# A decoder layer whose weights stream through SBUF: another order of the stream, unsplit query columns, nine full places in front

**Trace summary.** The page is one execution under the profiler, slowest core; times in us unless marked ns, Lnnn a source line. Parts: engine busy times, 40 slices in busy tenths (PEclk is TensorE's granted clock), DMA queues, the critical chain, the costliest instruction groups (busy, mean ns, idle before and its releaser), DMA issues.

```text
span 628.6 us, 5855 instructions; the slowest of 8 cores (625.0 to 628.6 us)
## 1 busy us (share of the span) xinstructions
PE 544.3 (87%) x2510; PEld 276.7 (44%) x2510; DVE 160.0 (25%) x221; ACT 125.6 (20%) x166; POOL 28.1 (4%) x25
## 2 busy tenths in 40 slices
PE   8899999999999999999999998877666666666663
PEld 7577776779986534343333333222212222221221
DVE  2677579869452104000000000000000000000004
ACT  3656555254354300100101000000000000000100
POOL 0001100023600010000000000000000000000000
PEclk9999999999999997888878888899999999999997
DMA  8999998896899999999999999999999999999991
GB/s 247 339 331 343 337 334 286 248 325 214 271 293 341 344 345 345 333 332 344 343 340 347 329 333 345 346 342 348 324 346 345 339 346 332 342 346 343 338 340 61
DMA packets 29658, 201.56 MB, mean 321 GB/s; under 512 B 3320, under 2 KB 3320, under 8 KB 7104
## 3 DMA queue, kind: packets, MB, share of 16 engines
q1 hardware_dynamic: 29232, 199.41, 93.9%
q0 software_dynamic: 400, 1.78, 0.8%
HBM read 200.65 MB, written 0.52 MB: 320 GB/s over the span
## 4 chain that ended last, share of the span: by engine, by line
PE 54%; DMA 43%; DVE 2%; SPq 1%; issue 0%; ACT 0%; DVEq 0%; ACTq 0%
DMA raw_late<-in_weights 27%; PE psum L654 21%; DMA raw<-in_weights 6%; DMA raw_last<-in_weights 5%; DMA raw_mix<-in_weights 3%; PE psum L596 3%; PE psum L598 3%; PE psum L597 3%; PE psum L711 2%; PE psum L713 2%; PE psum L712 2%; PE psum L633 2%; PE psum L1037 2%; DMA acc<-in_x_own 2%; PE psum L634 2%; PE psum L646 2%
## 5 line engine op out<-in xcount | busy, mean ns | idle before, releaser
L1507 DVE COPY evac<-psum 128x512 f32<-128x512 f32 x11 | 7.6, 692 | 306.8 <-PE psum L654 306.8
L654 PE MATMUL psum<-raw,x 128*64 128x512 f32 x224 | 58.8, 650 | 15.6 <-DMA raw<-in_weights 15.6
L1263 ACT COPY evac<-psum 128x512 f32<-128x512 f32 x11 | 6.4, 586 | 289.9 <-PE psum L654 289.9
L1090 ACT CAST w_hi<-raw 128x2048 fp32r<-128x2048 f32 (+3 forms) x29 | 50.9, 1764 | 56.6 <-PE psum L598 18.5
L502 DVE TENSOR_TENSOR raw_low<-raw,w_hi 128x2048 fp32r<-128x2048 f32 (+3 forms) x26 | 55.3, 2132 | 23.0 <-ACT w_hi L1090 23.0
L654 PE MATMUL psum<-raw_late,x 128*64 128x512 f32 x184 | 47.7, 647 | 9.9 <-DMA raw_late<-in_weights 9.9
L654 PE MATMUL psum<-raw_last,x 128*64 128x512 f32 x152 | 40.8, 666 | 9.9 <-DMA raw_last<-in_weights 9.9
L654 PEld LDWEIGHTS psum<-raw,x 128*64 128x64 f32 x224 | 15.7, 145 | 53.3 <-issue 33.6
L654 PE MATMUL psum<-raw,hidden 128*64 128x512 f32 x112 | 29.2, 646 | 5.9 <-DMA raw<-in_weights 5.9
L654 PE MATMUL psum<-raw_late,hidden 128*64 128x512 f32 x104 | 29.3, 690 | 4.9 <-DMA raw_late<-in_weights 4.9
L1037 PEld LDWEIGHTS psum<-table,evac 128*128 128x128 f32 x176 | 23.2, 206 | 20.9 <-issue 19.0
(11 more groups left out here) (234 smaller groups left out, 681.6 us busy)
## 6 DMA issues: line engine op xcount, KB each, us to landing
raw<-in_weights SPq DMA_DIRECT2D x74, 1024.0 KB, 31.9
raw_late<-in_weights SPq DMA_DIRECT2D x42, 1024.0 KB, 33.2
raw_last<-in_weights SPq DMA_DIRECT2D x32, 1024.0 KB, 33.1
raw_high<-in_weights SPq DMA_DIRECT2D x18, 1024.0 KB, 33.3
raw_early<-in_weights SPq DMA_DIRECT2D x7, 1024.0 KB, 31.9
raw<-in_x SPq DMA_DIRECT2D x6, 512.0 KB, 13.8
raw_spare<-in_weights SPq DMA_DIRECT2D x3, 1024.0 KB, 14.7
raw_early<-in_weights SPq DMA_DIRECT2D x3, 768.0 KB, 11.2
```

The lines of the kernel that those rows point to most:

```text
L654: return nc.tensor.matmul(psum[side * OWN:(side + 1) * OWN, bank, :], rows, weights, start=start, stop=stop, tile_position=(0, side * OWN))
L1090: nc.scalar.copy(parts_of(at)[0], raw_of(at)).then_inc(hi_done, 1)
```

**Starting point.**

| what | value |
|---|---|
| time, median of 3 runs | 630.81 us (630.78 to 630.92) |
| time of the profiled execution | 630.41 us |
| its span (core 3; the other cores 625.0 to 628.1) | 628.6 us |
| TensorE busy | 544.3 us (87%) |
| VectorE, ScalarE, GpSimd busy | 160.0, 125.6, 28.1 us |
| moved by DMA | 201.56 MB, mean 321 GB/s |
| share of the chain that ended last | TensorE 54%, DMA 43%, VectorE 2% |

**Reference program.**

```python
(u_pool, c_a, c_g, d_q, d_k, d_v, i_q, i_k, i_w,
 n_q, n_ck, n_cv, n_sk, n_sv, n_wk, n_wv, n_g) = jnp.split(x @ w_in[l], IN_OFFSETS, axis=-1)
y_pool = _pool_mixer(u_pool, pool_w[l], pool_scale[l])
y_conv = _conv_module(c_a, c_g, ...)            # GLU, causal depthwise conv (31), LayerNorm, swish, pointwise
y_dsa = _dsa_attention(d_q, d_k, d_v, i_q, i_k, i_w, slopes_dsa)
#   logits = einsum(iq, ik); score = einsum(relu(logits), iw); top 128 keys of each query; softmax over them
y_nsa = _nsa_attention(n_q, n_ck, n_cv, ...)    # compressed blocks, selected blocks, window
mix = jnp.concatenate([y_pool, y_conv, y_dsa, y_nsa], axis=-1)
x = _layernorm(DN_ALPHA * x + mix @ w_out[l], ln1_g[l], ln1_b[l])
gate, up = jnp.split(x @ w_gate_up[l], 2, axis=-1)
x = _layernorm(DN_ALPHA * x + (jax.nn.silu(gate) * up) @ w_down[l], ln2_g[l], ln2_b[l])
```

**Change tried.** The stream now brings the pieces of convolution, indexer query, pool, queries and compressed blocks first, then the four of keys, then those of values. The three kinds of query pieces are no longer split: they go through the same routine as "gate" and "up", with x's two halves added to one float32 tile of 64 columns. The front has nine places of full size (before: eight, and one for the smaller pieces). The first x and weights pieces are halved. The indexer's sum over heads goes to GpSimd, and TensorE makes one product of it in place of four. Keys and values use two of the three places of w_hi, so that the third opens for the stream after the last pool piece. The rows of the first LayerNorm are loaded after "dq" 3, ahead of acc.

```diff
-for _i in range(4):
-    STREAM += [("x", 0), ("cka", 0), ("ckb", 0), ("x", 1)] if _i == 0 else \
-        [("x", 2 * _i), ("ck", _i), ("x", 2 * _i + 1)]
-    STREAM += [("cg", _i), ("ca", _i)] + ([("iq", _i)] if _i < 3 else [])
-STREAM += [("keys", 0), ("iq", 3), ("pool", 0), ("nq", 0), ("cmp", 0)]
-STREAM += [(_name, _i) for _i in (1, 2) for _name in ("keys", "pool", "nq", "cmp")]
-STREAM += [("nq", 3), ("cmp", 3), ("pool", 3), ("keys", 3)]
-STREAM += [("v", 0), ("v", 1), ("dq", 0), ("v", 2), ("dq", 1), ("v", 3), ("dq", 2), ("dq", 3), ("pw", 0)]
+AFTER_CK = ((), (("cg", 0), ("ca", 0)), (("iq", 0), ("cg", 1), ("ca", 1), ("iq", 1)),
+            (("cg", 2), ("ca", 2), ("iq", 2), ("cg", 3), ("ca", 3)))
+STREAM = [("xs", 0), ("cks", 0), ("xs", 1), ("cks", 1), ("ckb", 0), ("x", 1)]
+for _i in range(1, 4):
+    STREAM += [("x", 2 * _i), ("ck", _i), ("x", 2 * _i + 1)]
+    for _name, _j in AFTER_CK[_i]:
+        STREAM += [(_name, _j)]
+STREAM += [("iq", 3), ("pool", 0), ("pool", 1), ("nq", 0), ("nq", 1), ("cmp", 0), ("pool", 2), ("cmp", 1), ("nq", 2), ("nq", 3),
+           ("pool", 3), ("cmp", 2), ("cmp", 3), ("dq", 0), ("dq", 1), ("dq", 2), ("dq", 3)]
+STREAM += [("keys", i) for i in range(4)] + [("v", 0), ("v", 1), ("pw", 0), ("v", 2), ("v", 3)]
 STREAM += [("out", k) for k in range(KT)]
...
-ROWS = ("out", "gate", "up", "down")
+ROWS = ("iq", "nq", "dq", "out", "gate", "up", "down")
...
-    return STREAM[n] in (("v", 1), ("dq", 0), ("v", 2), ("dq", 1), ("v", 3))
+    return STREAM[n] in (("v", 1), ("v", 2), ("v", 3))
...
-RAW_SLOTS, LATE_SLOTS, LAST_SLOTS = 7, 6, 5
+RAW_SLOTS, LATE_SLOTS, LAST_SLOTS = 9, 6, 5
...
+    HIGH_SLOT[_n] = _h % SPLIT_SLOTS if _n <= AT["pool", 3] else (_h + 1) % 2
...
-    (RAW_EARLY - 99, RAW_EARLY, None, ALWAYS, PIECE), (-90, RAW_MIX, None, MIX_END, MIX_WORDS),
-    (AT["keys", 2] + 0.5, RAW_LAST + 4, ("scores", None), RELU_END, PIECE),
-    (AT["nq", 3] + 1.5, RAW_LAST + 3, ("blocks", None), ALWAYS, PIECE)]
+    (AT["cmp", 3] + 0.5, RAW_LAST + 3, ("blocks", None), ALWAYS, PIECE)]
...
-                for a in range(2):
-                    nc.gpsimd.tensor_copy(own[:, ks, a * OWN:(a + 1) * OWN],
-                                          xk[:, a, ks, FIRST_OWN:SEQ].bitcast(F32)).then_inc(own_ready, 1)
+                high, low = (xk[:, a, ks, FIRST_OWN:SEQ].bitcast(F32) for a in range(2))
+                nc.gpsimd.tensor_tensor(own[:, ks, :], high, low, ALU.add).then_inc(own_ready, 1)
...
+            for j in range(IDX_PAIRS):
+                pool.wait_ge(relu_done, j + 1)
+                nc.gpsimd.tensor_scalar(relu[:, j, :], relu[:, j, :], idx_scale[:, j:j + 1], None, ALU.mult)\
+                    .then_inc(head_scaled, 1)
+                if j > 0:
+                    pool.wait_ge(head_scaled, j + 1)
+                    if j > 1:
+                        pool.wait_ge(head_summed, j - 1)
+                    nc.gpsimd.tensor_tensor(total, total, relu[:, j, :], ALU.add).then_inc(head_summed, 1)
...
             def own_quarter(name, i, bank):
-                own_piece(AT[name, i], K_PER * i, bank)
+                k_rows(AT[name, i], own, K_PER * i, bank)
...
-            for j in range(IDX_PAIRS):
-                mm = nc.tensor.matmul(psum[:, INDEX_BANK, :], idx_w[:, j, :], relu[:, j, :], start=j == 0,
-                                      stop=j == IDX_PAIRS - 1)
+            pe.wait_ge(head_summed, IDX_PAIRS - 1)
+            nc.tensor.matmul(psum[:, INDEX_BANK, :], fold, relu[:, 0, :], start=True, stop=True).then_inc(score_done, 1)
```

More of the change, by code:

```diff
@@ L106 @@
 SPLIT_NO = {n: s for s, n in enumerate(SPLIT)}
-HIGHS = [n for n in SPLIT if STREAM[n][0] != "x"]
-HIGH_NO = {n: h for h, n in enumerate(HIGHS)}
-RING = [n for n, (kind, _) in enumerate(STREAM) if n in HIGH_NO or kind in ROWS]
+HIGHS = [n for n in SPLIT if STREAM[n][0] not in ("x", "xs")]
+RING = [n for n, (kind, _) in enumerate(STREAM) if n in HIGHS or kind in ROWS]
 RING_NO = {n: r for r, n in enumerate(RING)}
-WORDS = [{"x": X_PER * SEQ, "ck": K_PER * W_CK, "cka": X_PER * W_CK, "ckb": X_PER * W_CK, "keys": K_PER * W_KEYS, "v": K_PER * W_V}.get(kind, PIECE)
+WORDS = [{"x": X_PER * SEQ, "ck": K_PER * W_CK, "xs": SEQ, "cks": W_CK, "ckb": X_PER * W_CK, "keys": K_PER * W_KEYS, "v": K_PER * W_V}.get(kind, PIECE)
          for kind, _ in STREAM]
@@ L166 @@
     OPENING += [(AT["v", _i] + 0.5, _a, ("window", _i), ALWAYS, PIECE),
-                (AT["v", _i] + 0.6, _b, ("window", _i), {RAW_SPARE: SPARE_END, RAW_SPARE + 1: ROWS_END}.get(_b, ALWAYS),
+                (AT["v", _i] + (0.4 if _b == RAW_SPARE else 0.6), _b, ("window", _i), {RAW_SPARE: SPARE_END, RAW_SPARE + 1: ROWS_END}.get(_b, ALWAYS),
                  PIECE)]
@@ L172 @@
             (AT["out", 6] + 0.8, RAW_LAST + 2, ("values", None), ALWAYS, PIECE)]
-OPENING += [(AT["dq", 3] + 0.5 + _h / 10, RAW_HIGH + _h, ("highs", None), ALWAYS, PIECE) for _h in range(SPLIT_SLOTS)]
+OPENING += [(HIGH_LAST[_h] + 0.5, RAW_HIGH + _h, ("highs", _h), ALWAYS, PIECE) for _h in range(SPLIT_SLOTS)]
 SLOT, BEFORE, USE = [], [], []
@@ L179 @@
     _open = [_o for _o in _open if _o[3] > _n]
-    _fit = [_o for _o in _open if _o[4] >= WORDS[_n] and (_o[1], _n) != (RAW_MIX, AT["keys", 3])]
+    _fit = [_o for _o in _open if _o[4] >= WORDS[_n]]
     _o = min(_fit, key=lambda o: o[:2])
@@ L252, in build @@
         with owning:
-            own = sb("own", [P, KT, 2 * OWN], F32R, owning)
+            own = sb("own", [P, KT, OWN], F32, owning)
         x1 = sb("x1", [P, KT, OWN])
+        mixing_rows = ExitStack()
+        with mixing_rows:
+            mix = sb("mix", [P, KT, OWN], F32, mixing_rows)
         hidden = sb("hidden", [P, 8, OWN])
         sb("hidden_end", [P, 8, OWN])
[L257 to L263, removed]
         window = ExitStack()
@@ L367, in raw_of @@
                 return raw_last[part][:, s - RAW_LAST, 0:WORDS[n]]
-            if s < RAW_MIX:
+            if s < RAW_HIGH:
                 return raw_spare[part][:, s - RAW_SPARE, 0:WORDS[n]]
-            if s < RAW_HIGH:
-                return raw_mix[part][:, 0:WORDS[n]]
-            return raw_high[:, s - RAW_HIGH, 0:WORDS[n]]
+            return (raw_high, w_hi)[part][:, s - RAW_HIGH, 0:WORDS[n]]
         loaded = [sem(f"loaded{i}") for i in range(N_SLOTS)]
@@ L494, in parts_of @@
             kind, i = STREAM[n]
+            if kind == "xs":
+                return tuple(xk[:, a, i, :] for a in range(2))
             if kind == "x":
                 return tuple(xk[:, a, X_PER * i:X_PER * (i + 1), :].rearrange("p k s -> p (k s)") for a in range(2))
-            return w_hi[:, HIGH_NO[n] % SPLIT_SLOTS, 0:WORDS[n]], raw_of(n, 1)
+            return w_hi[:, HIGH_SLOT[n], 0:WORDS[n]], raw_of(n, 1)
         def low_part(eng, engine, n, done):
@@ L520, in _ @@
                         used(sp, "v", piece)
-                    elif there == "scores":
-                        sp.wait_ge(score_done, 1)
                     elif there == "highs":
-                        used(sp, "dq", 3)
+                        let_go(sp, HIGH_LAST[piece])
                     elif there == "blocks":
@@ L592, in slabs @@
                     for at, m, bank in parts:
+                        if n == AT["keys", 0] and bank == DQ_BANK:
+                            pe.wait_ge(q_out, 2)
                         for q in range(X_PER * half, X_PER * (half + 1)):
@@ L599, in slabs, with first_slab @@
                 mm.then_inc(piece_used, 1)
[L601 to L605, removed]
+            def first_slab(tokens, weights, tiles):
+                hi, lo = parts_of(weights)
+                low_ready(pe, tokens)
+                low_ready(pe, weights)
                 for at, m, bank in CK_PARTS:
-                    for q in range(X_PER):
-                        k, cols = X_PER * half + q, slice(q * W_CK + at, q * W_CK + at + m)
+                    for q, k in enumerate(tiles):
+                        cols = slice(q * W_CK + at, q * W_CK + at + m)
                         to = psum[0:m, bank, :]
@@ L659, in whole_loaded, with k_rows @@
                 pe.wait_ge(loaded[SLOT[n]], 16 * USE[n])
-            def x1_piece(n, first_k, bank):
+            def k_rows(n, rows, first_k, bank):
                 whole_loaded(n)
@@ L665, in x1_piece @@
                     k = first_k + q
-                    mm = half(k % 2, bank, x1[:, k, :], raw_of(n)[:, q * SEQ:(q + 1) * SEQ], k < 2, k >= KT - 2)
+                    mm = half(k % 2, bank, rows[:, k, :], raw_of(n)[:, q * SEQ:(q + 1) * SEQ], k < 2, k >= KT - 2)
                 mm.then_inc(piece_used, 1)
@@ L872, in spread_row @@
                 for b, bank in enumerate(banks):
+                    rows = (first_norm, norm_rows)[half]
                     mm = nc.tensor.matmul(psum[:, bank, :], pick[0:8, 2 * half + i, :],
-                                          norm_rows[:, b * SEQ:(b + 1) * SEQ], start=True, stop=True)
```

(123 more changed lines are left out.)

175 lines of the change are left out of this document (74 added, 101 removed).

**Predicted.** Bound: the weight stream plus 18.8 us of standing still. Some 9.5 us less stall and most of the loss after 160 us, with 6 to 10 us of stall left, made 9 us gained: 621.5 us, 8 in 10 between 615 and 629.

**After the run.** Run time went up by 2.1%.

| | before | after |
|---|---|---|
| time, median | 630.79 us (630.39 to 630.92, 4 runs) | 641.58 us (641.09 to 650.26, 4 runs) |
| ratio of the times | | 1.0206, 95% interval 1.0133 to 1.0279 |
| time of the profiled execution | 630.41 us | 650.26 us |
| spans of its cores | 625.0 to 628.6 us | 633.7 to 647.8 us |

The change made the kernel slower by 10.8 us (medians; their ratio is 1.017, and the 1.0206 of the table counts the 650.26 us too). A fifth execution after took 643.98 us. In some executions of a kernel the cores of one die show a lower granted clock and the time is some 20 us longer; the medians and ranges of the runs further down hold these, the ratios leave them out.

The account below looks back on a forecast made before the run.

Parts of the forecast that it names:

- The time is that of the stream plus its standing still.: Whole kernel: time set by the weight stream, some 341 GB/s from 221 us on, plus the time it stands still.
- The stall of 18.8 us: Front: the stream's standing still for want of places, 18.8 us, is all the change can win, apart from the ends.
- its six slices: Profile slices said to run from 94 to 204 us (286, 248, 325, 214, 271, 293 GB/s), lacking 409 against 341 GB/s.
- The small savings: TensorE in the front: twelve whole query pieces save only 2 us; one indexer product for four saves 2.7 of 3.59 us.
- 7.5 - 4.7 = 2.8 us later: End of keys, start of values: stream 12.3 us further on, TensorE 7.5 us later less 4.7 saved; some 9.5 us less stall.
- the small loss after 160 us: Stream's loss among the values; values without dq between them should take most of it.
- The strongest way to the other side: Keys and values: w_hi waits and busy VectorE and ScalarE; should TensorE idle 15 us, the time ends near 636 us.

**Why the prediction was wrong.**

The kernel took 641.6 us where 621.5 us were predicted, and it was 10.8 us slower than before, not 9 us faster. The cause of the loss is twofold, and the runs price each half. First, the new order sets seventeen pieces that are cheap for TensorE (queries, pool, compressed blocks) in one row, with no keys piece between them: TensorE ran out of weights and came 16.6 us later to the values, whose use opens places for the stream. Second, SyncE's queue stood 14.1 us on a load whose place was that of the pointwise piece, not used yet, while other places were open. With three of the four keys pieces put back among the cheap ones alone the kernel took 633.2 us (8.4 us less); with only the place of the pointwise piece given out later, after that of the second values piece, it took 633.7 us (7.9 us less); with both it took 627.3 us (14.3 us less), under the 630.8 us of before. Either one left in place costs more than the rest of the change gains.

- *The time is that of the stream plus its standing still.* This held. By 200 us one core had moved 59.9 MB before, 57.7 MB after, 62.3 MB with both edits; at 341 GB/s these differences are 6.6 us lost and 7.0 us gained against before, and the spans of that core (626.7, 633.7, 619.0 us) differ by 7.0 and 7.7 us.
- *The stall of 18.8 us is all that the change can win.* The sum is right, though its six slices end at 188 us and not at 204. But it bounds a gain, and says nothing on how large the stall can grow: on one core after, the stretches from 140 to 190 us alone (299, 107, 105, 211, 82 GB/s in 10 us each) lack 26.4 us.
- *The small savings: 2 us by whole query pieces, 2.7 us by one product in place of four.* With whole query pieces alone, in the old order, the first values piece was used 1.2 us earlier, by less idle time: TensorE's busy time up to there was unchanged, where eight of the twelve pieces should have saved 1.4 us. The time stayed at 630.6 us. So this saving was not seen, but it is too small to decide anything. The 2.7 us were not tried alone.
- *With four dq pieces (the last of the queries) ahead of the keys, the stream is four pieces further when TensorE reaches the values, and TensorE comes there 7.5 - 4.7 = 2.8 us later.* This is the step that failed first: TensorE used the first values piece at 171.6 us in place of 155.0, 16.6 us later. The sum took TensorE's work for its time and put its waiting at nothing. A cheap piece needs 3.1 us of stream and 1.0 (compressed blocks) to 3.0 us (pool) of TensorE, so TensorE ran out of weights and was idle 10.8 us from 80 to 130 us, with the stream full at 333 to 343 GB/s; before, keys pieces (8.3 us of TensorE for 2.3 us of stream) stood among them and it was idle at no time from 40 to 220 us. With three keys pieces put back, these 10.8 us fell to 1.8. Of the 16.6 us, 8.2 are idle time (the start of the kernel gave 2.7 back) and 8.4 busy time, against the 2.8 forecast. Some 4 us of that excess of 5.6 are the clock, an estimate from the matmuls' spacing behind the two long pauses against that elsewhere (2.2 us lost from 88.7 to 93.5 us, 1.7 from 124.2 to 127.8); what makes up the remainder stays open. The prices of a query piece and of keys were at hand before the run: a running sum of stream time and of TensorE time, piece by piece, should have shown the crossing.
- *The values then follow each other and should take most of the small loss after 160 us.* This is the second step that failed. Each values piece does open three places, but SyncE waits for places in the order of its list. In the new list the place of the pointwise piece is given out between those of the first and the second values piece, while its product comes after the second: one load stood 14.1 us at the head, and those behind it could not go to places that were open. Before, the pointwise piece was the last of the front, and the same load waited 3.2 us. Giving the places out in the order of use brought 7.9 us.
- *The strongest way to the other side: two places of w_hi (the rounded halves of split pieces) and a busy VectorE and ScalarE hold TensorE up among keys and values, near 636 us.* The time fell on that side, but not that way: TensorE was busy all 60 us from 140 to 200 us. What starved it was ahead of the keys, and it was the stream. And it passed 636 us with less idle time than the 15 us that this way had counted on, 10.8 us; the queue's wait came on top.

How far each cause reaches by itself stays somewhat open. The edits overlap by 2 us. The one that puts the keys back also brings a wait of its own: TensorE then stands 4.3 us for the convolution on VectorE (3.9 us with both edits), which the changed kernel doesn't do, so 8.4 us is not the pure price of the starving; no run had the keys back without that wait. And with the four dq pieces set among the keys, the cheap row ahead of them kept, the kernel took 638.1 us (3.5 us less) with 9.3 us of idle TensorE left of 10.8, so the gain is not in proportion to the idle time. The ninth full place, the halved first pieces and GpSimd's sum over heads were not tried alone; all that is shown of them is that together with the rest of the change they leave the kernel 0.55% under the kernel before once both causes are gone.

**What to carry to other kernels.**

When pieces of a stream differ in what they cost the stream and what they cost the engine, mix the two kinds: keep two running sums in the new order, stream time and engine time, with the depth of the buffer between them. In this kernel a row of pieces cheap for the engine emptied the buffer and left the engine idle, and the row of dear ones that followed filled it and left the stream idle; both were paid. And where one queue issues the loads in order, give out places in the order in which their last reader really runs: after every move of a piece look in the trace for one long wait among the queue's waits, with the engine that frees the next places already past them. A move of pieces also moves the small work that stands between them, so look at what each engine waits for behind the moved piece: here the edit that cured the starving put 4.3 us of waiting for the convolution in its place.

**What the runs showed of the hardware.**

- TensorE's clock fell behind some pauses of a few us. After 4.07 us of idle time the matmuls of the first keys piece first started 0.23 us apart, then for about 3 us 0.43 us apart, then 0.23 again, which are the levels of 2.4 and 1.2 GHz; the granted clock of that stretch was 0.83. Core 6 after:

```profile
123.97 0.39 PE L604 MATMUL psum<-xk,w_hi 128*128 128x512 f32 x1
124.20 0.56 PE L605 MATMUL psum<-xk,raw_low 128*128 128x512 f32 x1
124.56 0.63 PE L603 MATMUL psum<-xk,w_hi 128*128 128x512 f32 x1
124.98 0.63 PE L604 MATMUL psum<-xk,w_hi 128*128 128x512 f32 x1
...
128.07 0.40 PE L603 MATMUL psum<-xk,w_hi 128*128 128x512 f32 x1
128.30 0.39 PE L604 MATMUL psum<-xk,w_hi 128*128 128x512 f32 x1
```

  It did not fall behind every one. With only the pointwise place given out later, the same matmuls came after 3.55 us of idle time and stayed 0.23 us apart (granted clock 1.00 from 120 to 130 us); with the dq pieces set among the keys they came after 2.83 us and were 0.43 apart from 115.7 to 118.7 us (0.83). The first of these two:

```profile
122.67 0.50 PE L603 MATMUL psum<-xk,w_hi 128*128 128x512 f32 x1 [3.55 <-DVE raw_low L495]
123.01 0.39 PE L604 MATMUL psum<-xk,w_hi 128*128 128x512 f32 x1
123.24 0.39 PE L605 MATMUL psum<-xk,raw_low 128*128 128x512 f32 x1
```

  The Trainium skill, "TensorE: Matmul & The Clock Gate", section "Wait — 56ns, not 53.3ns?", gives starts 426.7 ns apart for 512 columns with the array cold and 215.7 ns with it warm; the trace agrees for the slow level, and its 230 ns at the fast one stand a little above.
- The same lowered clock cost much in one stretch and nothing in another. In the profiled execution after, core 2 had 0.81 from 20 to 190 us and a span of 647.8 us, where core 6 of the same execution had 633.7; in that of before, core 0 had 0.81 from 300 to 440 us and a span of 625.2 us, where core 7 with 1.00 there had 625.4. In the front TensorE frees the places; from 300 to 440 us the stream sets the pace (341 GB/s on core 0). Only the profiled execution of each kernel shows where the clock fell, so how often the front is hit was not settled.
